# Expert weights laid out by partition, and late small vectors issued by SyncE, in a decoder layer with a routed feed-forward part

## The edit

The host lays out the expert weights anew. Before, partition p held rows 8p to 8p+7 of `w_mlp1` (already in runs of 32 KB for each half) and pairs of rows of `w_mlp2` in runs of 8 KB; after, rows are dealt out as k*128+p, and every load of 4 MB is 32 KB contiguous for a partition, with the two transfers of `w_mlp2` made one and its second semaphore gone. The gather and the transposes of the expert stage then read contiguous columns where they read strided ones. Twelve small transfers go from ACT's queue to SP's, between pieces 4 and 5 of the front.

```diff
-        w1 = t["w_mlp1"].rearrange("l e (p k) n -> (l e) p (k n)", k=KT)
-        w2 = t["w_mlp2"].rearrange("l e (q p j) n -> (l e) p q (j n)", p=P, j=PAIR)
+        w1, w2 = t["w_mlp1"], t["w_mlp2"]
...
+            def load_late_vectors():
+                # sg_bias x2, mod_late x4, post_rows x3 (late_in); wr, b2_sb, b1q (route_in)
+                ...
             for n in range(FRONT_PIECES):
                 s = n % FRONT_SLOTS
+                if n == MOD_LATE[0] + 1:
+                    load_late_vectors()
                 if n >= FRONT_SLOTS:
                     sp.wait_ge(*piece_done[n - FRONT_SLOTS])
...
             def load_w1(e, s, upper):
-                sp.dma_start(w1_dest(s), w1[e, :, upper * PIECE:(upper + 1) * PIECE]
-                             ).then_inc(slot_full[s], 16)
+                sp.dma_start(slot_rows(s), w1[e, upper]).then_inc(slot_full[s], 16)
 
             def load_w2(e, half):
-                for rows_half, pairs, done in (
-                        (slice(0, 4), slice(0, 2), slot_full[3 * half + 2]),
-                        (slice(4, 8), slice(2, 4), w2_rest_full[half])):
-                    sp.dma_start(w2_dest(3 * half + 2, rows_half), w2[e, :, pairs]).then_inc(done, 16)
+                s = 3 * half + 2
+                sp.dma_start(slot_rows(s), w2[e, 0]).then_inc(slot_full[s], 16)
...
-            for half in range(2):
-                act.dma_start(sg_bias[half * HD:(half + 1) * HD],
...
-            act.dma_start(wr, t["w_router"][0].rearrange("(k p) e -> p k e", p=P)
-                          ).then_inc(cols_in, 16)
-            act.dma_start(b2_sb, t["b_mlp2"][0]).then_inc(cols_in, 16)
-            act.dma_start(b1q[:], t["b_mlp1"].rearrange("l e (n c) -> (l e n) c", c=HALF)
-                          ).then_inc(cols_in, 16)
-            for i in range(4):
-                spread_vector(mod_late[:, i // 2, (i % 2) * QW:(i % 2 + 1) * QW],
-                              b_mod[D * (i + 2):D * (i + 3)], late_in)
-            spread_vector(post_rows[:, 0, 0:QW], t["g_post_mix"][0], late_in)
-            spread_vector(post_rows[:, 1, 0:QW], t["g_pre_ffn"][0], late_in)
-            spread_vector(post_rows[:, 1, QW:2 * QW], t["g_post_ffn"][0], late_in)
...
-            dve.wait_ge(cols_in, 16 * 13)
+            dve.wait_ge(cols_in, 16 * 8)
...
-            dve.wait_ge(late_in, 16 * 7)
+            dve.wait_ge(late_in, 16 * 9)
...
+            pe.wait_ge(route_in, 16 * 3)
...
                         last = mm(bank_x[part[q], :], sel[:, m, :],
-                                  h2[:, m, :].rearrange("t (n k) -> t n k", k=KT)
-                                  [:, :, PAIR * q:PAIR * (q + 1)],
+                                  h2[:, m, cols[q]],
                                   start=(m == 0), stop=(m == TT - 1))
...
                 for j in range(2):
-                    last = tr(bank[:, j * P:(j + 1) * P],
-                              rows_sb.rearrange("p (n j) -> p j n", j=PAIR)[:, j, :], ident[:])
+                    last = tr(bank[:, j * P:(j + 1) * P], rows_sb[:, j * P:(j + 1) * P], ident[:])
...
                 half_layer(bank_y, W[:, base + 2, 0:4], 0, actT, 0, True, None)
-                pe.wait_ge(w2_rest_full[base // 3], full_rest)
                 half_layer(bank_y, W[:, base + 2, 4:8], 0, actT, 1, True, res_full)
...
+def by_partition(w, rows):
+    e, d, n = w.shape[1:]
+    return w.reshape(e, rows, d // (rows * P), P, n).transpose(0, 1, 3, 2, 4).reshape(e, rows, P, -1)
...
+        if name in ("w_mlp1", "w_mlp2"):
+            a = by_partition(a, {"w_mlp1": 2, "w_mlp2": 1}[name])
```

More of the change, by code:

```diff
@@ L40 @@
 NQ, QW = 4, D // 4
-PAIR = 2
 QUARTER = 32
@@ L215, in layer_program @@
         br_sg_full = sem("br_sg_full")
-        w2_rest_full = [sem("w2_rest_full_even"), sem("w2_rest_full_odd")]
         distance_ready = sem("distance_ready")
@@ L232, in layer_program @@
         mod_evac, modT_full, late_in = sem("mod_evac"), sem("modT_full"), sem("late_in")
+        route_in = sem("route_in")
         hT_dve, hT_act = sem("hT_dve"), sem("hT_act")
@@ L275, in layer_program, with slot_rows @@
         w_out = piece(t["w_out"][0])
-        w1 = t["w_mlp1"].rearrange("l e (p k) n -> (l e) p (k n)", k=KT)
-        w2 = t["w_mlp2"].rearrange("l e (q p j) n -> (l e) p q (j n)", p=P, j=PAIR)
+        w1, w2 = t["w_mlp1"], t["w_mlp2"]
         def w1_half(s):
             return W[:, s].rearrange("p k n -> p (k n)").rearrange("p (k n) -> p k n", n=2 * D)
-        def w1_dest(s):
+        def slot_rows(s):
             return W[:, s].rearrange("p k n -> p (k n)")
-        def w2_dest(s, rows_half):
-            return W[:, s, rows_half].rearrange("p k n -> p (k n)").rearrange("p (q n) -> p q n", q=2)
         x_dram = t["x"].rearrange("b (t p) n -> p (b t) n", p=P)
@@ L307, in _, with spread_vector @@
         def _(sp):
+            def spread_vector(dst, src, done):
+                sp.dma_start(dst, src.rearrange("(q n) -> q n", n=QW).unsqueeze(1).to_broadcast(
+                    [NQ, QUARTER, QW])).then_inc(done, 16)
+            def load_late_vectors():
+                for half in range(2):
+                    sp.dma_start(sg_bias[half * HD:(half + 1) * HD],
+                                 t["sg_b"].rearrange("l (j h) t -> (l h) j t", h=2)[half:half + 1]
+                                 .to_broadcast([HD, 4, P])).then_inc(late_in, 16)
+                for i in range(4):
+                    spread_vector(mod_late[:, i // 2, (i % 2) * QW:(i % 2 + 1) * QW],
+                                  t["b_mod"][0, D * (i + 2):D * (i + 3)], late_in)
+                spread_vector(post_rows[:, 0, 0:QW], t["g_post_mix"][0], late_in)
+                spread_vector(post_rows[:, 1, 0:QW], t["g_pre_ffn"][0], late_in)
+                spread_vector(post_rows[:, 1, QW:2 * QW], t["g_post_ffn"][0], late_in)
+                sp.dma_start(wr, t["w_router"][0].rearrange("(k p) e -> p k e", p=P)
+                             ).then_inc(route_in, 16)
+                sp.dma_start(b2_sb, t["b_mlp2"][0]).then_inc(route_in, 16)
+                sp.dma_start(b1q[:], t["b_mlp1"].rearrange("l e (n c) -> (l e n) c", c=HALF)
+                             ).then_inc(route_in, 16)
             for n in range(FRONT_PIECES):
                 s = n % FRONT_SLOTS
+                if n == MOD_LATE[0] + 1:
+                    load_late_vectors()
                 if n >= FRONT_SLOTS:
@@ L548, in _ @@
                 act.dma_start(dst, src.to_broadcast([P, src.shape[1]])).then_inc(cols_in, 16)
-            for half in range(2):
-                act.dma_start(sg_bias[half * HD:(half + 1) * HD],
-                              t["sg_b"].rearrange("l (j h) t -> (l h) j t", h=2)[half:half + 1]
-                              .to_broadcast([HD, 4, P])).then_inc(cols_in, 16)
-            act.dma_start(wr, t["w_router"][0].rearrange("(k p) e -> p k e", p=P)
-                          ).then_inc(cols_in, 16)
-            act.dma_start(b2_sb, t["b_mlp2"][0]).then_inc(cols_in, 16)
-            act.dma_start(b1q[:], t["b_mlp1"].rearrange("l e (n c) -> (l e n) c", c=HALF)
-                          ).then_inc(cols_in, 16)
-            for i in range(4):
-                spread_vector(mod_late[:, i // 2, (i % 2) * QW:(i % 2 + 1) * QW],
-                              b_mod[D * (i + 2):D * (i + 3)], late_in)
-            spread_vector(post_rows[:, 0, 0:QW], t["g_post_mix"][0], late_in)
-            spread_vector(post_rows[:, 1, 0:QW], t["g_pre_ffn"][0], late_in)
-            spread_vector(post_rows[:, 1, QW:2 * QW], t["g_post_ffn"][0], late_in)
             act.wait_ge(modT_full, 1)
@@ L1285, in gather @@
                     for q in range(NQ):
-                        last = mm(bank_x[part[q], :], sel[:, m, :],
-                                  h2[:, m, :].rearrange("t (n k) -> t n k", k=KT)
-                                  [:, :, PAIR * q:PAIR * (q + 1)],
+                        last = mm(bank_x[part[q], :], sel[:, m, :], h2[:, m, cols[q]],
                                   start=(m == 0), stop=(m == TT - 1))
@@ L1322, in half_layer, with expert_block @@
                     last.then_inc(done, 1)
-            def expert_block(base, full, full_rest):
+            def expert_block(base, full):
                 prev = pe.snap(blk)
@@ L1380, in turns @@
                     full = pe.snap(16 * i + 16 * first)
-                    full_rest = pe.snap(16 * i + 16)
                     with pe.Fori(0, n) as _c:
-                        expert_block(3 * half, full, full_rest)
+                        expert_block(3 * half, full)
             turns(0)
@@ L1406 @@
     for name in _INS:
-        a = np.ascontiguousarray(inputs[name])
+        a = np.asarray(inputs[name])
+        if name in ("w_mlp1", "w_mlp2"):
+            a = by_partition(a, {"w_mlp1": 2, "w_mlp2": 1}[name])
+        a = np.ascontiguousarray(a)
         arrays[name] = a
```

## What the kernel has to compute

```python
c_act = jax.nn.silu(c)
mod = (c_act @ w_mod[l] + b_mod[l])[:, None, :]
shift1, scale1, gate1, shift2, scale2, gate2 = jnp.split(mod, 6, axis=-1)
h = rmsnorm(x, g_pre_mix[l]) * (1.0 + scale1) + shift1
z = h @ w_in[l] + b_in[l]                      # 256 x 1024 by 1024 x 3840
...
h = rmsnorm(x, g_pre_ffn[l]) * (1.0 + scale2) + shift2
y = moe_ffn(h, w_router[l], b_router[l], w_mlp1[l], b_mlp1[l], w_mlp2[l], b_mlp2[l])
# per expert e, for the rows xb routed to it:
#   hb = xb @ w1[e] + b1[e]        w1[e]: 1024 x 2048, 8 MB
#   act = clamped SwiGLU of hb
#   act @ w2[e] + b2[e]            w2[e]: 1024 x 1024, 4 MB
```

## The kernel as it stood

| what | value |
|---|---|
| median of 3 runs | 1223.68 us (1222.37 to 1224.87) |
| the profiled execution | 1221.8 us, its span 1220.1 us |
| PE busy | 977.5 us (80%) |
| ACT, DVE, POOL busy | 167.4, 157.2, 97.6 us |
| bytes moved | 461.46 MB, mean 378 GB/s over the span |
| packets | 46607, of which 21751 are under 8 KB |
| chain that ended last | PE 52%, DMA 35%, ACT's queue 4% |
| issue to landing, the `w_in` transfers of 2 MB (issued at 12.3 and 15.6 us) | median 33.1 us |
| issue to landing, expert weights, 4 MB and 2 MB | median 36.4 and 39.6 us |

### One profiled run, no edit

One profiled execution on the slowest core, in us unless ns is written; L12 is line 12 of the kernel. 1 busy time (PEld: TensorE's weight loads), 2 busy tenths in 40 slices (PEclk: granted clock), 3 DMA queues, 4 the chain that ended last, 5 costly groups with the idle time before them and its releaser, 6 DMA issues.

```text
span 1220.1 us, 31583 instructions
## 1 busy us (share of the span) xinstructions
PE 977.5 (80%) x13385; PEld 603.4 (49%) x13386; DVE 157.2 (13%) x356; ACT 167.4 (14%) x433; POOL 97.6 (8%) x311
## 2 busy tenths in 40 slices
PE   3149999996979796966696879998969987789974
PEld 1038787744645353533353545554535554445542
DVE  0001311335101000100010101111101110101102
ACT  2011512122101010100010101111101110101111
POOL 0000000001101010100010101111101110101100
PEclk9669999995999898988898989999989998989998
DMA  8943458568999999999999996999999999999996
GB/s 317 362 172 139 170 215 351 212 285 340 424 426 427 429 428 428 431 434 429 429 429 429 428 426 295 411 431 430 430 430 430 430 430 430 429 426 429 425 428 287
DMA packets 46607, 461.46 MB, mean 378 GB/s; under 512 B 4142, under 2 KB 6999, under 8 KB 21751
## 3 DMA queue, kind: packets, MB, share of 16 engines
q1 hardware_dynamic: 41056, 456.14, 89.3%
q10 hardware_dynamic: 5526, 4.97, 1.3%
HBM read 458.48 MB, written 2.62 MB: 378 GB/s over the span
## 4 chain that ended last, share of the span: by engine, by line
PE 52%; DMA 35%; ACTq 4%; SPq 2%; ACT 2%; issue 2%; another core or an unknown queue 1%; DVE 1%; POOL 0%; POOLq 0%; DVEq 0%
DMA weight_slots<-w_mlp 32%; PE banks L1319 27%; PE banks L1096 7%; DMA weight_slots<-parked 3%; PE banks L1286 3%; PE banks L1310 2%; PE banks L1296 2%; PE banks L1215 2%; PE banks L1227 2%; ACTq L502 2%; SPq L323 1%; PE banks L1059 1%; PE banks L1135 1%; PE banks L1303 1%
## 5 line engine op out<-in xcount | busy, mean ns | idle before, releaser
L1319 PE MATMUL banks<-weight_slots,work_sb 128*32 128x256 f32 x9408 | 576.7, 394 | 76.0 <-DMA weight_slots<-w_mlp 48.8
L1319 PEld LDWEIGHTS banks<-weight_slots,work_sb 128*32 128x32 f32 x9408 | 312.5, 114 | 301.4 <-DMA weight_slots<-w_mlp 58.4
L1310 PE MATMUL banks<-b1q,bsel 128*32 128x256 f32 x784 | 68.3, 423 | 79.1 <-DMA weight_slots<-w_mlp 72.2
L1096 PE MATMUL banks<-weight_slots 128*128 128x256 f32 x400 | 89.2, 385 | 39.0 <-DVE weight_slots L778 39.0
L1003 DVE TENSOR_SCALAR work_sb<-banks 128x256 f32<-128x256 f32 x49 | 20.8, 425 | 701.4 <-PE banks L1319 701.4
L1096 PEld LDWEIGHTS banks<-weight_slots 128*128 128x128 f32 x400 | 76.8, 193 | 51.1 <-issue 40.8
L469 POOL TENSOR_TENSOR gsel<-sel,gates 128x128 f32<-128x128 f32 x98 | 37.1, 399 | 736.5 <-PE banks L1352 736.2
L707 ACT ACTIVATE work_sb<-work_sb 128x256 f32<-128x256 f32 x49 | 20.4, 417 | 461.9 <-DVE work_sb L1003 461.9
L1310 PEld LDWEIGHTS banks<-b1q,bsel 128*32 128x32 f32 x784 | 24.0, 118 | 108.0 <-DMA weight_slots<-w_mlp 78.0
L1286 PE MATMUL banks<-h,sel 128*32 128x256 f32 x800 | 59.7, 417 | 2.6 <-POOL sel L463 2.6
L1296 PE MATMUL banks<-work_sb,gm 32*128 32x256 f32 x800 | 57.3, 400 | 0.6 <-ACT work_sb L718 0.6
(11 more groups left out here) (189 smaller groups left out, 463.6 us busy)
## 6 DMA issues: line engine op xcount, KB each, us to landing
weight_slots<-w_mlp SPq DMA_DIRECT2D x64, 4096.0 KB, 36.4
weight_slots<-w_mlp SPq DMA_DIRECT2D x64, 2048.0 KB, 39.6
weight_slots<-w_mod SPq DMA_DIRECT2D x4, 4096.0 KB, 17.2
weight_slots<-w_mod SPq DMA_DIRECT2D x4, 2048.0 KB, 18.7
weight_slots<-w_in SPq DMA_DIRECT2D x2, 4096.0 KB, 23.5
weight_slots<-w_in SPq DMA_DIRECT2D x2, 2048.0 KB, 33.1
weight_slots<-w_out SPq DMA_DIRECT2D x1, 4096.0 KB, 20.9
weight_slots<-w_in SPq DMA_DIRECT2D x1, 3072.0 KB, 17.1
```

What stands on the lines that cost most here:

```text
L1096: last = mm(b[:, 0:SEQ], w[:, k, cols], hT[:, k, :], start=(k == 0), stop=(k == KT - 1))
L1310: mm(bank[part[q], :], bsel[:, bias_row + q // 2, :], b1q[:, (q % 2) * QW:(q % 2 + 1) * QW], start=True, stop=False)
L1319: last = mm(bank[part[q], :], turned[:, at:at + BLK], w[:, k % 4, c:c + QW], start=(begins and k == 0), stop=(k == KT - 1))
```

## Measured

Faster: a run takes 3.2% less time than it did.

| | before | changed |
|---|---|---|
| median | 1223.69 us (1222.37 to 1224.87) | 1184.0 us (1181.39 to 1186.51) |
| ratio, 95% interval | | 0.9676 (0.9652 to 0.9699) |
| profiled execution, its span | 1221.8, 1220.1 us | 1184.51, 1182.8 us |

A forecast was written before the change was run, and what follows sets the result against it. The prediction took TensorE to bound the front, save one hole, and the DMA engines' 429 GB/s the expert stage, except around 720 to 780 us. It summed 1223.7 - 37 - 2 + 4 - 1 = 1188 us, expecting 1187, range 1179 to 1196.

The forecast's parts named there:

- The hole in the front closes, worth 37 us: Front: with ScalarE free before the transposes end, TensorE starts the input projection near 42 us instead of 78.95, 37 us saved.
- SyncE can carry the pushing in its free time: Front: SyncE pushes the twelve transfers between 46 us and the next piece at about 71, which has 30 us of slack.
- The rest of the front moves up whole: Front after the input projection: it hangs on TensorE, so all of it moves earlier with the 37 us saved.
- Larger packets for `w_mlp2` give 2 us of 0 to 5: Expert stage, streaming at 429 GB/s: fewer, larger packets for `w_mlp2` may gain 0 to 5 us, taken as 2.
- One transfer for `w_mlp2` gives 4 us back: Expert stage: first four k steps wait for all of `w_mlp2`; 1.9 us lost at the end, about as much where TensorE lags.
- Elsewhere the longer wait is hidden: Expert stage, outside the end and the stretch TensorE limits: the stream hides TensorE's wait for the merged transfer, no loss.
- The feared loss of 61 us: Expert stage rival: merged transfer costs 1.9 us at each of 32 experts, about 1247 us in all; slower had chance 0.03.
- Contiguous reads give TensorE 1 us: Expert stage, gather and transposes: contiguous reads gain perhaps 1 us in the stretch that TensorE limits.

## Review

### Why the prediction was right, and which term it missed

The main cause of the gain: ScalarE was free for the modulation copy when the copy's data was ready. Before, it spent the time pushing small transfers into its queue while the DMA engines were fully busy, and copied the modulation rows 39 us after TensorE had them ready. The input projection started at 43.55 us instead of 78.95. With only the twelve transfers moved from ScalarE's queue to SyncE's, the kernel took 1186.92 us, 36.0 less than before in the same series; with only the new weight layout it took 1221.33, 1.6 less. The whole change gave 39.7 (1223.69 to 1184.0 us).

- *The hole in the front closes, worth 37 us.* Right; 35.4 us in the trace. The estimate had TensorE starting near 42 us. It started at 43.55, held last by the first half of the projection weights, 30.8 us after their issue at 12.7 us; the estimate's own figures (issue at 12.3, 33 us to landing) would have given 45, not 42. That it is the issuing engine's own time and not the traffic was tested: with the twelve transfers pushed by ScalarE again, after the copy but ahead of its first tile evacuation, the kernel took 1213.26 us, and TensorE stood for 27.5 us with its three output banks full, since ScalarE empties them.
- *SyncE can carry the pushing in its free time.* Right in effect. It was thought that the pushing would be over before the next piece could be issued at about 71 us. SyncE began its last but one small transfer only at 77.7 us and issued the next piece at 81.0, some 8 us after TensorE had freed its slot; that piece was needed only from 107.5 us on, and TensorE never waited for it.
- *The rest of the front moves up whole.* Right: the expert stage's first long matmul group went from 305.2 to 269.96 us.
- *Larger packets for `w_mlp2` give 2 us of 0 to 5.* This is the term that was mis-sized, and outside its own 0 to 5. The stream in its memory-bound stretches went from 428.7 to 432.2 GB/s, which for 402.7 MB is about 8 us by estimate. With the same single transfer cut back to runs of 8 KB the rate was 428.2 GB/s and the kernel took 1192.78 us, 8.8 more than the changed one. The 2 us came from no row; the stage is some 900 us long, and 3 GB/s in 430 are 6 us there.
- *One transfer for `w_mlp2` gives 4 us back.* Right in size against the kernel before: 1.7 us at the end (3.66 us of matmuls after the last weights instead of 1.94) and 2.8 us in the stretch where TensorE holds the stream back (12.8 us of streaming lost instead of 10.0). The part at the end depends on the weights being late there. With two transfers of 16 KB runs they were there in time, the last layer also ran in one piece of 3.66 us, and TensorE waited 0.65 us less before it. That kernel took 1182.29 us, 1.7 less than the changed one, intervals overlapping. So whether one or two transfers is better at these run lengths is not settled.
- *Elsewhere the longer wait is hidden.* Right, and it had to be for the forecast to hold. TensorE's waits for expert weights are much the same in sum (120.3 us in the changed kernel, 121.0 before, over the two groups of matmuls that wait for them), and the DMA share of the memory-bound windows stays at 1.00 to 1.01. The feared loss of 61 us, one half layer for each of 32 experts, did not come. The DMA engines had other transfers to work on: a 4 MB transfer landed 35.9 us (median) after its issue and takes 9.7 us at 432.2 GB/s by estimate.
- *Contiguous reads give TensorE 1 us.* Not separated. A gather matmul's median went from 392 to 379 ns, a transpose's weight load from 204 to 141 ns; both only matter in the stretch that TensorE limits.

The sum was 1188 us, given as 1187, and 1184.0 was measured: the front gave 1.6 us less than forecast, the stream about 5 to 6 more. The terms of the new layout (2 and 1 us gained, 4 lost) came to a loss of 1 us; alone it measured a gain of 1.6. So the sign of that part was missed, and the total is right because the front carries it.

The Trainium skill ("DMA: Bandwidth & Descriptors", section "Issuing engines are not separate DMA queues") says that spreading DMAs over engines saves only the sequencer's time to start them, "which is usually small relative to the DMA itself". The first half of that fits the expert stage, where the stream ran at 428.5 GB/s with only the twelve transfers moved and at 428.7 before. The second does not hold here: before the change ScalarE's sequencer spent 9.6 us on one transfer of 128 KB (a bias of the experts) that landed 21.6 us after its issue, and the hole that such pushing left was worth 35 of 1224 us.

### What to carry to other kernels

Before ascribing a hole to the engine that it waits for, look at what that engine's own sequencer does: a row with "issue" as the releaser, beside long queue rows of the same engine, is pushing, and it belongs on an engine that has nothing due. While the DMA engines are fully busy with queued weights, even a transfer of 128 KB can hold its issuer for microseconds (up to 9.6 here), so its place in the program counts more than its size. In a long stretch at the DMA engines' limit, compare rates to a tenth of a per cent over all its windows, and weigh longer runs against the later start that a larger transfer gives its reader.

### What the runs showed of the hardware that was not expected

Run length still matters above 8 KB. With `w_mlp2` in runs of 8, 16 and 32 KB, and `w_mlp1` in 32 KB throughout, the memory-bound windows ran at 428.2, 430.5 and 432.2 GB/s. From 8 to 32 KB there are 12288 packets fewer (46094 and 33806 in all); if the 8.8 us between those kernels were all theirs, that is 8.8*16/12288 = 11 ns of an engine for each packet, an estimate and an upper bound, as the hole in the stream differs too. The Trainium skill ("DMA: Bandwidth & Descriptors", section "Where 436 GB/s comes from") puts the ceiling of the SBUF ports at 435.2 GB/s. The mean of 432.2 measured here lies just under it, though single slices of the page read up to 442, so these runs do not show that the ports are the limit. The same section has about 358 GB/s bind for loads from HBM; this one core sustained 428 to 432, and the measurement decides.

How long a push holds its engine went with how busy the DMA engines were. All loads of this paragraph are 128 KB. In the kernel before:

```profile
41.77 9.59 ACTq L555 DMA_DIRECT2D work_sb<-b_mlp  x1
...
72.94 1.26 ACTq L502 DMA_DIRECT2D post_rows<-g_post_mix  x1
...
65.00:70.00 5.00, 0.00 (x0) 0.00 (x0) 0.00 (x0) 0.00 (x0) 0.00 (x0) 0.50 1.03 396
...
75.00:80.00 5.00, 1.05 (x3) 0.90 (x4) 1.91 (x5) 1.91 (x6) 0.00 (x0) 0.50 0.27 91
```

Up to 70 us the DMA share was 1.03 or more and ScalarE needed 21.0 us for the four loads of the late modulation biases, 5.3 each; from 72.9 us on, with the share falling to 0.27, the next three took 1.3, 2.1 and 1.4 us. With these transfers pushed by ScalarE further down in its program, two of the three took 7.4 us each at a share of 1.03 to 1.04, and the third 3.4 when the share had fallen to 0.47. SyncE pushed the four bias loads in 12.9 us in the changed kernel, 3.2 each, at a share of 1.02 falling to 0.77. Why it needed less than ScalarE's 15.5 us for them further down in its program no run separates.
